# Gate and up products on four quarter tiles of 264 columns instead of two paired tiles and one plain tile of 352

**Profile.** One profiled execution on the slowest core, in us unless ns is written; L12 is line 12 of the kernel. 1 busy time (PEld: TensorE's weight loads), 2 busy tenths in 40 slices (PEclk: granted clock), 3 DMA queues, 4 the chain that ended last, 5 costly groups with the idle time before them and its releaser, 6 DMA issues.

```text
span 4892.6 us, 88908 instructions; the slowest of 8 cores (4872.5 to 4892.6 us)
## 1 busy us (share of the span) xinstructions
PE 4504.6 (92%) x30768; PEld 2930.7 (60%) x30780; DVE 2903.9 (59%) x4862; ACT 966.3 (20%) x1983; POOL 963.8 (20%) x1052
## 2 busy tenths in 40 slices
PE   0499999998989999999999999998896699999998
PEld 0266666664556666666566666665575466666665
DVE  7448777764455677777747777774425334444555
ACT  1410100015305100010140100013335430100002
POOL 0100211114004111121141111113543231111110
PEclk9899999999999999999999999999998899999999
DMA  9688899986475677877748777764657644444443
GB/s 287 152 177 167 180 177 180 181 171 133 77 191 121 148 176 178 181 170 177 170 96 191 179 178 177 178 154 91 138 100 144 127 70 78 80 77 78 79 79 104
DMA packets 438164, 708.54 MB, mean 145 GB/s; under 512 B 86752, under 2 KB 128608, under 8 KB 437344
## 3 DMA queue, kind: packets, MB, share of 16 engines
q0 software_dynamic: 171424, 335.66, 43.4%
q1 hardware_dynamic: 266304, 367.18, 25.3%
HBM read 1006.66 MB, written 31.72 MB: 212 GB/s over the span
## 4 chain that ended last, share of the span: by engine, by line
PE 83%; DMA 5%; DVE 4%; issue 2%; ACT 2%; SPq 2%; POOL 1%; another core or an unknown queue 0%; DVEq 0%; ACTq 0%; POOLq 0%
PE bank L1315 26%; PE bank L1298 26%; PE bank L1364 25%; DMA SB<-wstream 2%; DVE SB L1634 2%; PE bank L1460 2%; PE bank L1402 2%; PE bank L1434 1%; PE bank L1374 1%; SPq L2032 1%; POOL SB L1912 1%; DMA yphase<-SB 1%; ACT SB L1490 1%; DMA hphase<-SB 1%; SPq L2013 1%
## 5 line engine op out<-in xcount | busy, mean ns | idle before, releaser
L1315 PE MATMUL bank<-SB 128*128 128x352 bf16 x9536 | 1498.0, 315 | 20.0 <-ACT SB L1490 13.0
L1364 PE MATMUL bank<-SB 128*128 128x352 bf16 x9216 | 1421.3, 313 | 24.0 <-DMA SB<-wstream 13.0
L1298 PE MATMUL bank<-SB 128*128 128x352 bf16 x8456 | 1316.5, 312 | 3.6 <-DVE SB L1683 2.6
L1315 PEld LDWEIGHTS bank<-SB 128*128 128x128 bf16 x9536 | 935.5, 98 | 515.4 <-issue 21.2
L1364 PEld LDWEIGHTS bank<-SB 128*128 128x128 bf16 x9216 | 897.8, 98 | 500.1 <-issue 31.7
L1298 PEld LDWEIGHTS bank<-SB 128*128 128x128 bf16 x8456 | 825.7, 98 | 437.0 <-issue 5.2
L1766 DVE SCALAR_TENSOR_TENSOR SB<-bank,SB 128x352 f32<-128x352 f32 x1248 | 721.0, 581 | 387.8 <-PE bank L1364 377.7
L1634 DVE SCALAR_TENSOR_TENSOR SB<-SB 128x512 f32<-128x512 f32 x1080 | 878.4, 813 | 53.6 <-DMA SB<-adaw 23.1
L1903 POOL DMA_DIRECT2D SB<-wstream x324 | 252.4, 780 | 1617.4 <-PE bank L1364 1013.9
L1925 POOL TENSOR_TENSOR SB<-SB 128x352 bf16<-128x352 f32 x151 | 139.8, 926 | 1600.5 <-ACT SB L1520 1600.5
L1724 DVE TENSOR_TENSOR SB<-SB 128x1024 bf16<-128x1024 bf16 x604 | 392.4, 686 | 23.9 <-DMA SB<-wstream 9.6
(11 more groups left out here) (94 smaller groups left out, 2097.8 us busy)
## 6 DMA issues: line engine op xcount, KB each, us to landing
SB<-wstream POOLq DMA_DIRECT2D x295, 1024.0 KB, 11.7
SB<-adaw SPq DMA_DIRECT2D x1152, 256.0 KB, 6.8
SB<-wstream POOLq DMA_DIRECT2D x32, 768.0 KB, 9.0
xspill<-SB SPq DMA_DIRECT2D x20, 704.0 KB, 5.1
SB<-xspill SPq DMA_DIRECT2D x20, 704.0 KB, 8.0
SB<-xT SPq DMA_DIRECT2D x3, 2816.0 KB, 25.8
outT<-SB SPq DMA_DIRECT2D x12, 704.0 KB, 3.3
SB<-hphase SPq DMA_DIRECT2D x48, 88.0 KB, 3.5
```

The lines of the kernel that those rows point to most:

```text
L1298: ins = e.matmul(bank[z[0]][:, 0:TN], lhsT=weights[:, kc, :], rhs=moving[:, kc, :], start=(opens and kc == 0), stop=(kc == 7), skip_group_ ...
L1315: ins = e.matmul(bank[z[0]][:, 0:TN], lhsT=pc[:, kc * 256 + half * 128:kc * 256 + half * 128 + 128], rhs=hb[:, kc, ts_[ti]], start=(kc == ...
L1364: ins = e.matmul(bank[y[0]][:, 0:TN], lhsT=pc[:, j * 512 + dcl * 128:j * 512 + dcl * 128 + 128], rhs=AB[:, chunks[j], ts_[ti]], start=(j = ...
```

**Old kernel.**

| | before |
|---|---|
| time, median of 2 runs (range) | 4984.01 us (4892.14 to 5075.88) |
| profiled execution | 4894.2 us, span of the slowest core 4892.6 us |
| TensorE busy | 4504.6 us, 92% |
| TensorE weight loads busy | 2930.7 us, 60% |
| VectorE busy | 2903.9 us, 59% |
| ScalarE busy | 966.3 us, 20% |
| GpSimd busy | 963.8 us, 20% |
| share of TensorE in the chain that ended last | 83% |

**Reference program.**

```python
def modulate(h, shift, scale):
    return h * (1 + scale[:, None, :]) + shift[:, None, :]

def swiglu_ffn(h, w_in, w_out):
    # w_in: (D, 2*D_FF) = [gate | up]; w_out: (D_FF, D)     D = 2048, D_FF = 5632
    gate, up = jnp.split(h @ w_in, 2, axis=-1)
    return (jax.nn.silu(gate) * up) @ w_out

mod = (cond @ ada_w[i] + ada_b[i]).reshape(bsz, N_SUB, N_MOD, D_MODEL)
h = modulate(rms_norm(x, norm_g[i, 0]), shift[:, 0], scale[:, 0])
x = x + 0.5 * gate[:, 0, None, :] * swiglu_ffn(h, ffn_w_in[i, 0], ffn_w_out[i, 0])
```

**Change tried.** Paired blocks no longer have two paired tiles and a plain one, but two pairs of quarter tiles (264 columns each), both in the seven-product form. The two pairs alternate: first three products of pair 0, then three of pair 1, then two and two, then two and two. They hold six banks (0 to 5) instead of four and one of the output banks. There are eight sums instead of four, five buffers of weight differences instead of six, and four buffers for the modulation loads instead of six. Each of the temporaries of a pair exists twice. The modulation is paced at 3.0 us a step instead of 2.6.

```diff
+TQ = 264
-NADA = 6
+NADA = 4
-ADA_US = 2.6
+ADA_US = 3.0
-ADA_LAT = 9.0
+ADA_LAT = 8.0
...
-            y = self.ynext()
+            y = self.bank(6) if self.inside else self.ynext()
...
-        summed = self.nsum - 4 if first else None
-        za, zb, zc = self.bank(0), self.bank(1), self.bank(2)
-        self.emit("pair_open", za, zb, zc, i, n, summed, self.piece_wait(i))
-        self.emit("pair_a", za, zb, n)
-        self.emit("pair_u", zb, n)
-        self.tick(3.6)
-        for k in range(4 if after else 0):
-            after(k)
-        zg = self.bank(3)
-        self.mm16(idx, i, 0, 2, zg)
-        self.tick(2.4)
-        self.emit("pair_mid", za, zb, i, n, summed)
-        self.emit("pair_w", zb, n)
-        self.emit("pair_c22", zc, n)
-        self.emit("pair_s1", za, n)
-        self.tick(2.4)
-        zu = self.ynext()
-        self.mm16(idx, i, 1, 2, zu)
-        tb, gone = self.tnext()
-        self.emit("glu", zg, zu, tb, gone, sl, 2)
...
-        self.emit("pair_close", zb, zc, i, n, summed)
-        self.emit("pair_c21", zb, n)
-        self.emit("pair_s2", zb, n)
-        self.emit("pair_c12", zc, n)
-        self.emit("pair_out", za, zc, sl, n)
...
-        self.tick(4.8)
+        summed = self.nsum - 8 if first else None
+        self.inside = True
+        x = [self.bank(b) for b in (0, 1, 2)]
+        y = [self.bank(b) for b in (3, 4, 5)]
+        mix = after or (lambda k: None)
+        self.emit("pair_open", 0, x, i, n, summed, self.piece_wait(i))
+        self.emit("pair_a", 0, x, n, list(self.tf_gone) if first else [])
+        self.emit("pair_u", 0, x, n)
+        self.tick(1.8)
+        mix(0)
+        self.emit("pair_open", 1, y, i, n, summed, None)
+        self.emit("pair_a", 1, y, n, [])
+        self.emit("pair_u", 1, y, n)
+        self.flush_late()
+        mix(1)
+        mix(2)
+        self.tick(1.8)
+        for p, z in ((0, x), (1, y)):
+            self.emit("pair_mid", p, z, i, n, summed)
+            self.emit("pair_w", p, z, n)
+            self.emit("pair_c22", p, z, n)
+            self.emit("pair_s1", p, z, n)
+            self.tick(1.8)
+        self.flush_late()
+        mix(3)
+        for p, z in ((0, x), (1, y)):
+            self.emit("pair_close", p, z, i, n, summed)
+            self.emit("pair_c21", p, z, n)
+            self.emit("pair_s2", p, z, n)
+            self.emit("pair_c12", p, z, n)
+            self.emit("pair_out", p, z, sl, n)
+            self.tick(2.7)
+        self.flush_late()
...
-    mixed = [carve(1024, at=MIX0 + i * 1024).rearrange("p (c m) -> p c m", c=8) for i in range(6)]
+    mixed = [carve(1024, at=MIX0 + i * 1024).rearrange("p (c m) -> p c m", c=8) for i in range(5)]
...
-                ins = e.matmul(bank[z[0]][:, 0:TN], lhsT=weights[:, kc, :], rhs=moving[:, kc, :],
+                ins = e.matmul(bank[z[0]][:, 0:TQ], lhsT=weights[:, kc, :], rhs=moving[:, kc, :],
```

More of the change, by code:

```diff
@@ L176, in __init__ @@
         self.nsum = 0
+        self.inside = False
         self.gate = None
@@ L494, in out_unit @@
         for j, upto in ((0, n - 2), (n - 2, n - 1), (n - 1, n)):
-            for by in ("dve", "pool"):
-                there = [at for at in ats[:upto] if at[2] == by]
+            for by in ((2, 0), (0, 1), (0, 2), (1, 1), (1, 2)):
+                there = [at for made_at in ats[:upto] for at in made_at if at[2] == by]
                 if there and self.once("ab", max(there)):
@@ L550, in sum_step, with paired @@
         self.nsum += 1
-        self.emit("sum", k, self.nsum, self.h_at[idx, 1], [self.slot_gone[q] for q in (4, 5)] if k == 3 else [])
-        if k == 3:
+        if k == 4:
             assert not self.slot_held & {4, 5}
             self.slot_held |= {4, 5}
+        self.emit("sum", k, self.nsum, self.h_at[idx, 1 + k // 4], [self.slot_gone[q] for q in (4, 5)] if k == 4 else [])
     def mix_step(self, k, i):
         self.emit("mix", k, i, self.nblock, self.piece_landed(i) if k == 0 else None)
-    def paired(self, idx, sl, i, first, after):
+    def paired(self, sl, i, first, after):
@@ L574, in paired @@
-        self.emit("pair_w", zb, n)
-        self.emit("pair_c22", zc, n)
-        self.emit("pair_s1", za, n)
-        self.tick(2.4)
-        zu = self.ynext()
-        self.mm16(idx, i, 1, 2, zu)
-        tb, gone = self.tnext()
-        self.emit("glu", zg, zu, tb, gone, sl, 2)
-        tok = ("free%d" % zu[0], zu[1] + 1)
-        self.tf_gone[tb] = tok
-        self.ab_at[sl, 2] = (len(self.steps), tok, "dve")
-        self.emit("pair_close", zb, zc, i, n, summed)
-        self.emit("pair_c21", zb, n)
@@ L587, in paired @@
-        self.emit("pair_s2", zb, n)
-        self.emit("pair_c12", zc, n)
-        self.emit("pair_out", za, zc, sl, n)
-        for ti in range(2):
-            self.ab_at[sl, ti] = (len(self.steps), ("pair_m%d" % (ti + 1), n + 1), "pool")
-        self.flush_late()
-        self.tick(4.8)
-        return ("full2", zc[1] + 1)
+        summed = self.nsum - 8 if first else None
+        self.inside = True
+        x = [self.bank(b) for b in (0, 1, 2)]
+        y = [self.bank(b) for b in (3, 4, 5)]
@@ new lines, in paired @@
+        self.flush_late()
[8 more added lines that the diff above has]
+        self.flush_late()
+        for ti, made in enumerate((((0, 1), (0, 2)), ((0, 2), (1, 1)), ((1, 1), (1, 2)))):
+            self.ab_at[sl, ti] = [(len(self.steps), ("pair%d_m%d" % (p, m), n + 1), (p, m)) for p, m in made]
@@ L596, in ffn @@
+        self.inside = False
+        return ("full5", y[2][1] + 1)
     def ffn(self, l, s, on_next):
@@ L620, in in_unit @@
             self.tf_gone[tb] = tok
-            self.ab_at[sl, ti] = (len(self.steps), tok, "dve")
+            self.ab_at[sl, ti] = [(len(self.steps), tok, (2, 0))]
             self.tick(2.4, rate)
@@ L639, in in_fc @@
                         if st0 == 4:
[L640 to L644, removed]
+                            for k in {(1, 2): (0,), (1, 3): (1,), (2, 0): (2, 3), (2, 1): (4, 5, 6), (2, 3): (7,)}.get((ti, q), ()):
+                                self.sum_step(k, idx)
+                            for k in (0, 1, 2, 3) if (ti, q) == (2, 2) else ():
+                                mix(k)
                     if ti == 1:
@@ L650, in in_fc @@
                 nxt[0] = fc + 1
-                done = self.paired(idx, chunk_slot(l, f, fc), i, fc == st0, None if last else mix)
+                done = self.paired(chunk_slot(l, f, fc), i, fc == st0, None if last else mix)
                 if fc == NFC - 1:
@@ L660, in in_fc @@
                 if fc == st0 - 1:
-                    for k in ((0, 1), (2, 3), ())[ti]:
+                    for k in ((0, 1), (2, 3, 4, 5), (6, 7))[ti]:
                         self.sum_step(k, idx)
-                    for k in ((), (0, 1), (2, 3))[ti]:
+                    for k in (0, 1, 2, 3) if ti == 2 else ():
                         mix(k)
@@ L796, in u_unit @@
             self.tf_gone[tb] = ("u", self.n_u)
-            self.ab_at[ec, ti] = (len(self.steps), ("u", self.n_u), "dve")
+            self.ab_at[ec, ti] = [(len(self.steps), ("u", self.n_u), (2, 0))]
             self.tick(2.4)
@@ L1133, in build_program @@
     AB = carve(16 * T).rearrange("p (c t) -> p c t", c=16)
-    half = 8 * TN
+    half = 8 * TQ
     SUM0 = AB0 + NAB * T
-    MIX0 = SUM0 + 3 * half
-    cur[0] = MIX0 + 6 * 1024
+    MIX0 = SUM0 + 6 * half
+    cur[0] = MIX0 + 5 * 1024
     ring += [carve(PIECE, at=AB0 + 16 * T + i * PIECE) for i in range(NS - NSF)]
-    assert AB0 + 16 * T + (NS - NSF) * PIECE <= cur[0]
-    sums = [carve(half, at=SUM0 + i * half).rearrange("p (c t) -> p c t", c=8) for i in range(3)]
-    sums.insert(2, hb[:, 0:8, TN:2 * TN])
-    mixed = [carve(1024, at=MIX0 + i * 1024).rearrange("p (c m) -> p c m", c=8) for i in range(6)]
+    LN0 = AB0 + 16 * T + (NS - NSF) * PIECE
+    assert LN0 + 352 <= cur[0]
+    sums = [[carve(half, at=SUM0 + (3 * p + i) * half).rearrange("p (c t) -> p c t", c=8) for i in range(3)] for p in range(2)]
+    for p in range(2):
+        sums[p].insert(2, hb[:, 0:8, (2 * p + 1) * TQ:(2 * p + 2) * TQ])
+    mixed = [carve(1024, at=MIX0 + i * 1024).rearrange("p (c m) -> p c m", c=8) for i in range(5)]
     smalls = carve(NSM * 2, F32)
@@ L1148, in build_program @@
     ada_buf = {"ada%d" % i: carve(ACOL * 2, F32) for i in range(NADA)}
+    TMP0 = cur[0]
     rstd = [carve(TN * 2, F32) for _ in range(NT)]
@@ L1159, in build_program @@
     condf = carve(32, F32)
-    lnst = carve(176, F32)
+    lnst = carve(176, F32, at=LN0)
     cv_at = [AB0]
@@ L1187, in build_program @@
         ada_buf["pada%d" % i] = carve(ACOL * 2, F32, at=AB0 + i * T)
-    pa, ps1, pc21, pu, pw = rstd[0], rstd[1], rstd[2], nbuf[0], nbuf[1]
+    assert 20 * TQ <= 16 * TN
+    pa, ps1, pc21, pu, pw = [[carve(2 * TQ, F32, at=TMP0 + (5 * p + i) * 2 * TQ) for p in range(2)] for i in range(5)]
+    tq = [slice(q * TQ, (q + 1) * TQ) for q in range(4)]
     def quarter(i, kh, side):
@@ L1259, in build_program @@
```

(132 more changed lines are left out.)

**Effect.** Change in run time: +0.49%.

The changed kernel is not faster but a little slower: the ratio of its time to the time before is 1.0049, with a 95% interval of 1.0026 to 1.0072. The kernel before takes 4889.7 to 4898.8 us and the changed one 4904.9 us and more. Both also have executions in which one die runs slower (up to 5.7 ms), which the medians over all executions (4919.9 us after, 5136.8 us before) mix in; the ratio and the times from here on are those of the faster executions.

A forecast was written before the change was run, and what follows sets the result against it. TensorE was taken to bound the kernel where the change acts. Gross minus 82 us, with 10 us back for stalls and 25 plus 10 us for modulation, gave net minus 37 us: 4855 from 4892 us, 4805 to 4905 us for 8 in 10.

The forecast's parts named there:

- The gross gain of TensorE: Paired blocks: 13.10 us falls to 12.51 us each, 89 us over 151 blocks, less 7 us for matmul starts: 82 us.
- 24 more starts a block: Paired blocks: 24 more matmul starts each, for which 7 us were taken off the 89 us gain.
- Stalls in the blocks and at their ends: Paired blocks: VectorE busy about 10.4 of 12.5 us, about 2 us slack per result, so only 10 us lost.
- The rival in the forecast: Paired blocks: in-order VectorE at 83% delays TensorE by 0.7 us each; part of the case near 4950 us, no separate chance.
- The price of the late modulation: Second feed-forward: about 40 steps forced, some 25 us, plus 10 us for work moved into the convolution.
- The 10 us set aside for modulation work in the convolution: Convolution: the slower pace moves modulation work there, where none was, costing 10 us more.
- The strongest way to the other side: Forced steps wait for loads (1.7 us a step), VectorE delays blocks by 0.7 us: gain gone, near 4950 us; no separate chance.

**Why the prediction was wrong.**

The forecast was 4855 us, 37 us faster than 4892 us, out of a gross gain of 82 us less 10 us of stalls in the blocks and 35 us for the modulation. Measured, the kernel is slower by 0.49% (0.26 to 0.72%), some 24 us, outside the range of 4805 to 4905 us and on the other side.

**The main cause.** The slower pace of the modulation costs more than the quarter tiles gain. The modulation is background work, 1152 steps of one load and one VectorE operation, spread at 3.0 us a step instead of 2.6. With 2.6 us put back, and nothing else, the changed kernel takes 4836.1 us instead of 4904.9 us at best, and the median core's span falls from 4891.8 to 4823.4 us. With the old tiles and four load buffers, the slow pace makes it 4958.6 us instead of 4893.4 us. In the trace the cost is two gaps in which TensorE waits for VectorE to finish modulation steps that are all due at once: 53.8 us between 1456 and 1511 us, where the norm of the second feed-forward needs them, and 18.3 us up to 1763.8 us, behind its first group of blocks, 72.1 us in all. With the old pace 9.2 us of them are left.

**The gross gain of TensorE, forecast at 0.54 us a block.** Right in kind, and 10% too large in size. Eight blocks without a gap took 105.02 us of old tiles and 101.06 us of new ones (start to start, the latter in the changed kernel with the old pace), so 13.13 and 12.63 us a block, 0.50 us less, times 151 is 75 us. TensorE's busy time over the span fell by 69 us; the 6 us between were not followed up. A matmul of 264 columns costs 101.06 us / 896 = 112.8 ns and one of 352 columns 105.02 us / 704 = 149.2 ns, both at the full granted clock of 1.00 (2.4 GHz), which is 110.0 and 146.7 ns of columns and 2.5 to 2.8 ns on top. So 24 more starts a block take 0.09 us of the gain, 14 us in all, where the forecast took off 7. The Trainium skill ("TensorE: Matmul & The Clock Gate", "Wait — 56ns, not 53.3ns?") states a start-to-start time of the columns at 2.4 GHz and about 2.5 ns for each warm matmul; the two measurements agree within 0.3 ns.

**Stalls in the blocks and at their ends, forecast at 10 us.** Right: with pace and buffers equal, the quarter tiles brought 11 us more idle time, 5.7 us of it ahead of the blocks' matmuls and 5.7 us ahead of the output products, where a group ends and the first product waits for the last bank to be read. VectorE was busy 51.8 us in the 102.0 us of eight blocks without modulation, against 42.6 of 105.0 before. With 4.2 steps of 0.79 us that is 9.8 us of 12.6. The rival in the forecast that a fuller VectorE delays each block by 0.7 us did not come: TensorE was idle ahead of all 16,912 matmuls of the blocks for 9.1 us together. The quarter tiles are worth 58.0 us net.

**The price of the late modulation, forecast at 25 us plus 10 us.** This is the step that failed. The number of steps was nearly right: the forecast had about 40 forced, and the kernel's list has 43 left at the first point that needs them, the norm of the second feed-forward (the kernel before is 6 steps ahead there, not 16). But they were priced at 0.6 us each, less than VectorE's own 0.8 us, as if TensorE had other work to hide them behind. It has none: its last output product ends at 1456.0 us, VectorE begins on the forced steps at 1456.7 us, and the next matmuls wait for the norm and so for all of them. The 10 steps left at the second such point, behind the first group of blocks, were not in the sum, and cost 18.3 us. So 53 steps cost 72.1 us, 1.36 us each: some 41 us are VectorE's own time, 22.4 us its waits for the loads of the steps, and the rest mostly the closing of the blocks of 16 with ScalarE. The waits for loads are also why ten steps cost as much as sixteen: 7.4 us in the first wait and 7.0 us in the last, against 3.7 and 4.4 us in the two full blocks. The 10 us set aside for modulation work in the convolution went unused in large part: TensorE's idle time from 3450 to 4000 us went from 89.8 to 98.3 us, 9 us, but 5 us less stood idle in the 100 us ahead of it. Put in 68 us, measured by putting the pace back, for the 35 forecast, and 58 us for the 72 of the net gain, and the sum is 10 us slower; the medians of the cores' spans before and after, 4884.0 and 4891.8 us, are 8 us apart, and the slowest cores 14 us.

**The strongest way to the other side** was named as forced steps that wait for their loads with four buffers, at 1.7 us a step, together with the delay in the blocks. Its first half was partly so: the steps cost 1.36 us each, nearer to 1.7 than to the 0.6 us of the forecast, and 0.4 us of that were waits for loads. But four buffers cost nothing unless steps are forced: with the old pace and the old tiles they took 4893.4 us, as before, and the slow pace with six buffers still 4946.6 us. The four buffers added 12 us only once the slow pace had left steps to force through them.

What stays open: whether six buffers would make the changed kernel better than 4836 us; this was not tried.

**What to carry to other kernels.**

Work that is paced in the background has a deadline, and the schedule's slack to it is a number that can be counted before anything is run. If a change slows the pace, count the steps left at each deadline and price each at its full length and its wait for its load, here 1.36 us for an operation of 0.8 us. Assume nothing hidden behind it unless the order of steps shows other work for the engine that waits; here it had none. When a change couples a gain in the main loop with a tuning constant elsewhere, run the two parts apart: here one was worth 58 us and the other cost 65 to 72, and together they nearly cancelled.

**What the runs showed of the hardware.**

The granted clock in the gap was 0.50, the lower of the two levels (1.2 GHz), after 1.00 in the 60 us before, while TensorE was busy for 2.1 of 52 us. That added little: the first 128 matmuls of 352 columns behind the gap took 21.0 us, against 19.3 us for 128 of the same line at 1330.9 us, and in the 88 us behind the gap it was 0.99 on average again. The Trainium skill's section on what the clock gate does says that an idle TensorE drops to 1.2 GHz, which this agrees with ("TensorE: Matmul & The Clock Gate", "What's actually happening").

A modulation load of 256 KB landed in 4.6 us (the median over the changed kernel). Behind eight reloads of the residual of 704 KB each, issued by the same engine over 41.7 us, the first one could be issued only at 1341.7 us and took 22.0 us to land; VectorE waited 29.2 us for it, and TensorE 17.4 us through VectorE and ScalarE. The kernel before has that gap too, 17.3 us, under the name of another line, and VectorE waits 22.4 us there.

More loads in flight landed later. While the forced steps ran in the kernel with the old tiles and the slow pace, the median load took 3.5 us with four buffers and 4.5 us with six.
